# Expert rows for four strips of 32 tokens instead of two of 64, with a v ring of 8 buffers, then 12

**Profile.** How to read it: one execution, slowest core, us unless ns; L and a number is a source line. 1 busy time by engine, 2 the same in 40 slices (tenths; PEclk the granted TensorE clock), 3 DMA queues, 4 the chain that set the end, 5 groups by cost and what they waited for, 6 DMA issues and landing times.

```text
span 1882.7 us, 19791 instructions
## 1 busy us (share of the span) xinstructions
PE 1402.9 (75%) x5470; PEld 640.0 (34%) x5470; DVE 1223.2 (65%) x3431; ACT 547.6 (29%) x1467; POOL 1068.1 (57%) x1082
## 2 busy tenths in 40 slices
PE   8999998976876798765799566656666666767665
PEld 5444444532443354322244232323232333332111
DVE  1015453377666677766766688878787888898643
ACT  2112542243434454422122122232222232223201
POOL 3020000057566657776656777776777777677773
PEclk9999999987988888887899888888887888887778
DMA  9999996789899979999999999999999999999996
GB/s 328 369 359 371 372 350 234 246 286 405 333 403 384 376 283 402 401 401 396 385 404 360 401 409 409 409 410 409 409 409 409 409 409 409 400 394 409 408 409 242
DMA packets 226141, 706.48 MB, mean 375 GB/s; under 512 B 21152, under 2 KB 46656, under 8 KB 226008
## 3 DMA queue, kind: packets, MB, share of 16 engines
q0 software_dynamic: 166912, 612.40, 83.8%
q1 hardware_dynamic: 59120, 92.82, 14.1%
HBM read 700.65 MB, written 72.61 MB: 411 GB/s over the span
## 4 chain that ended last, share of the span: by engine, by line
DMA 37%; PE 26%; issue 16%; POOL 10%; DVE 9%; ACT 2%; SPq 0%; DVEq 0%; POOLq 0%; ACTq 0%
DMA XS<-in_peer_u_dram,e_all 18%; DMA arena<-in_peer_u_dram,e_all 7%; DMA WR<-in_peer_v_dram,arena 6%; POOL WR L659 6%; PE bank L947 5%; PE bank L1059 4%; PE bank L1076 4%; PE bank L1175 3%; PE bank L1154 3%; DMA GT<-in_peer_u_dram,e_all 3%; POOL XS L659 2%; DVE XS L1463 2%; POOL arena L659 2%; PE bank L1196 2%; DMA WR<-out_dram 1%
## 5 line engine op out<-in xcount | busy, mean ns | idle before, releaser
L1059 PE MATMUL bank<-WR,arena 128*64 128x512 f32 x1728 | 513.8, 739 | 222.8 <-DMA WR<-in_peer_v_dram,arena 220.2
L659 POOL DMA_INDIRECT WR<-in_peer_v_dram,arena x432 | 423.3, 980 | 200.1 <-issue 137.1
L659 POOL DMA_INDIRECT XS<-in_peer_u_dram,e_all x258 | 276.0, 1070 | 210.4 <-DVE e_all L1432 75.0
L1059 PEld LDWEIGHTS bank<-WR,arena 128*64 128x64 f32 x1728 | 147.4, 167 | 535.5 <-issue 506.4
L781 ACT ACTIVATE wS<-gelus 64x2 f32<-64x2 f32 x512 | 102.9, 201 | 711.8 <-DVE gelus L1490 707.3
L1463 DVE SCALAR_TENSOR_TENSOR XS<-XS,bank 128x1024 f32<-128x1024 f32 x144 | 174.4, 1220 | 74.4 <-DMA XS<-in_peer_u_dram,e_all 70.7
L1463 DVE SCALAR_TENSOR_TENSOR GT<-GT,bank 128x1024 f32<-128x1024 f32 x126 | 152.6, 1220 | 77.6 <-DMA GT<-in_peer_u_dram,e_all 75.0
L1463 DVE SCALAR_TENSOR_TENSOR XS<-XS,GT 128x1024 f32<-128x1024 f32 x114 | 138.3, 1226 | 91.6 <-DMA XS<-in_peer_u_dram,e_all 90.1
L659 POOL DMA_INDIRECT arena<-in_peer_u_dram,e_all x128 | 127.7, 998 | 40.5 <-issue 37.7
L659 POOL DMA_INDIRECT GT<-in_peer_u_dram,e_all x126 | 120.2, 954 | 46.9 <-issue 30.9
L1463 DVE SCALAR_TENSOR_TENSOR arena<-arena,bank 128x1024 f32<-128x1024 f32 x90 | 109.9, 1221 | 11.7 <-DMA arena<-in_peer_u_dram,e_all 8.8
(11 more groups left out here) (234 smaller groups left out, 2118.6 us busy)
## 6 DMA issues: line engine op xcount, KB each, us to landing
out_dram<-in_cache_a_k_dram POOLq DMA_DIRECT2D x8, 4064.0 KB, 51.3
out_dram<-in_cache_a_v_dram POOLq DMA_DIRECT2D x8, 4064.0 KB, 52.5
WR<-in_w_in_dram SPq DMA_DIRECT2D x8, 2048.0 KB, 24.0
GT<-in_w_peer_q_dram SPq DMA_DIRECT2D x14, 1024.0 KB, 13.2
WR<-in_w_out_dram SPq DMA_DIRECT2D x6, 2048.0 KB, 18.6
WR<-in_peer_v_dram,arena POOLq DMA_INDIRECT x432, 13.9
WR<-in_w_branch_a_dram SPq DMA_DIRECT2D x6, 1024.0 KB, 8.8
WR<-in_w_branch_b_dram SPq DMA_DIRECT2D x6, 1024.0 KB, 12.3
```

What stands on the lines that cost most here:

```text
L659: nc.gpsimd.indirect_dma_start(dst, None, table, bass.IndirectOffsetOnAxis(ap=idx, axis=0))\
L1059: last = nc.tensor.matmul(b[c][R * j:R * j + R, :], diag[p // QUAD % 4][:, s % 4, :], V[V_AT[s]][:, c * CHUNK:(c + 1) * CHUNK], start=Fals ...
```

**Starting point.**

| what | value |
|---|---|
| median of 3 runs | 1891.31 us (1891.1 to 1901.58) |
| the profiled execution | 1884.75 us, span 1882.7 us |
| TensorE busy | 1402.9 us (75%), granted clock 0.871 |
| VectorE busy | 1223.2 us (65%) |
| ScalarE busy | 547.6 us (29%) |
| GpSimd busy | 1068.1 us (57%) |
| DMA over the span | 706.48 MB, mean 375 GB/s |
| q0, the gathers and the copies that GpSimd starts | 612.40 MB, 83.8% of the DMA engines' span |
| chain that ended last | DMA 37%, TensorE 26%, issue 16%, GpSimd 10%, VectorE 9%, ScalarE 2% |

**Reference program.**

```python
def expert_block(args):                    # xb (128, 1024), eb and gb (128, 128)
    xb, eb, gb = args
    u = jnp.take(u_tab, eb, axis=0)
    act = gelu(jnp.einsum('cd,ced->ce', xb, u))
    v = jnp.take(v_tab, eb, axis=0)
    return jnp.einsum('ce,ced->cd', gb * act, v)

y = h + peer(RMSNorm(h))                   # then the final RMSNorm
```

**Patch.** A gather of `v` now holds four experts for 32 tokens (`G = 4`, `R = 32`). `regroup` makes 4 x 4 copies of 32 partitions instead of 2 x 2 of 64, for the indices of each head and for the weights of each quad. The diagonal tile has 4 x 32 columns instead of 4 x 64. TensorE waits for four landed gathers, then runs its eight matmuls in four strips of 32 output partitions, and a `v` buffer is released with the three others of its group. The ring of `v` has 8 buffers up to quad 80 and 12 from there; before it had 8, 10 from quad 56 and 12 from quad 80.

```diff
--- before.py
+++ after.py
@@ -40,7 +40,7 @@
 SLOT0, LAG = 29, 2


-G = 2
+G = 4
 R = P // G
 NHEADS = TILES * PH
 UQ = (TILES * SLOTS + DEC) // QUAD
@@ -236,7 +236,7 @@


 UR, VR = 8, 12
-WIDER_U, WIDER_V, WIDEST_V = 44 * QUAD, 56 * QUAD, 80 * QUAD
+WIDER_U, WIDEST_V = 44 * QUAD, 80 * QUAD


 def u_buffer(s):
@@ -245,9 +245,7 @@

 def v_buffer(s):

-    if s < WIDER_V:
-        return s % 8
-    return (s - WIDER_V) % 10 if s < WIDEST_V else (s - WIDEST_V + 10) % 12
+    return s % 8 if s < WIDEST_V else (s - WIDEST_V) % 12


 U_AT, U_FILL, U_OLD = ring(TILES * SLOTS + DEC, u_buffer)
```

**Estimate beforehand.** The prediction took the gathers, with DMA engines full, to bound the peer phase. From 1891 us it added 14 for ScalarE's copies and 3 for the ring, less 8 for TensorE's saving: 1900 us, range 1868 to 1945.

**Effect.** Slower: a run takes 0.56% more time than it did.

| | kernel before | changed kernel |
|---|---|---|
| median of 18 runs each | 1896.56 us (1889.07 to 1904.68) | 1907.64 us (1898.82 to 1914.28) |
| ratio | | 1.0056, 95% interval 1.0039 to 1.0072 |
| profiled execution, its span | 1884.75 us, 1882.7 us | 1911.05 us, 1908.8 us |
| granted clock of TensorE | 0.871 | 0.775 |

The change costs 0.56%, about 11 us. The two profiles stand 26 us apart, mostly because the one of before is a run 12 us under its median; their difference is used for where time is lost, the medians for how much. A line of the changed kernel has a number lower by two than the same line before.

A forecast was written before the change was run, and what follows sets the result against it.

The forecast's parts named there:

- the gathers set the pace late: Peer phase: DMA engines full, 409 GB/s at 1200 to 1400 us; the change moves only work beside the gathers.
- ScalarE's copies as the main loss, in the early slots, 14 us: Regrouping, 4 to 16 copies, 2.5 us more per quad; about 0.3 us lasting delay in each of 46 attention slots.
- ScalarE's chain with VectorE's maxima: Early attention slots: ScalarE stands in a chain with VectorE's maxima, 147.1 us of waits; lasting delay expected there.
- The ring with buffers that come free in fours, 3 us: Eight-buffer v ring frees four at once; GpSimd's 24.0 us of waits about double, mostly absorbed by transfers in flight: 3 us.
- The strips, 8 us given back: TensorE's quad matmuls, four column strips at once instead of two: saving in the early slots gives back perhaps 8 us.
- The price that the prediction read: TensorE's eight matmuls per quad of v, read as 3.68 us, of which some may go with four strips.
- The strongest way to the other side: Attention slots limited by TensorE, not ScalarE: strips shorten them 0.6 us each, 28 us, ending at 1863 us; faster 0.17.
- The two wrong terms: Early slots: 3 us lost to the v ring freeing four buffers at once, 8 us given back by TensorE's strips.

The follow-up runs named there:

- run 12: Not a run's label: part of "a run 12 us under its median", the profiled execution of the unchanged kernel before, 1884.75 us against its median of 1896.56 us.

**Why the prediction was right, and where its sum was not.**

The forecast was 1900 us from 1891, a small loss within 1%, with a range of 1868 to 1945 us. Measured were 1907.64 us against 1896.56, ratio 1.0056. The loss is the rest of three effects, which lie mainly in the slots where attention runs beside the expert gathers: ScalarE's 16 small copies cost 0.85%, a ring of `v` whose buffers come free in fours costs 0.64% alone and 0.84% with TensorE's wait for four gathers, and four strips of matmuls, with the smaller diagonal, give back 1.1%.

1. That the gathers set the pace late, and that nothing done beside them counts there, was right. Between 1200 and 1400 us the kernel moved 409 GB/s before and 407 after, although TensorE's busy time fell from 120.50 to 98.64 us and ScalarE's rose from 53.83 to 114.31. With the small copies put only into the late slots of the kernel before, the ratio was 1.0012 (0.9996 to 1.0028).

2. ScalarE's copies as the main loss, in the early slots, 14 us: right in place and size. With the small copies alone on the kernel before, the time rose by 10.9 us (1911.14 against 1900.24), though they took only 2.41 us per quad there and 3.36 us in the changed kernel. With them put back to four in the changed kernel (which then gathers wrong rows, but as many), its ratio fell from 1.0056 to 0.9971, 0.85% or 16 us. The prediction looked for the delay in ScalarE's chain with VectorE's maxima; that wait fell from 147.1 to 100.9 us, and the delay showed one step on. Between 420 and 1000 us TensorE stood 36.2 us for ScalarE to empty the transposed probabilities, 26.1 us with the small copies alone, 11.9 us before and 10.7 us with the four copies put back. The program gives TensorE its work in a fixed order, so the quads' matmuls behind it come late, and with them the buffers; that last link is argued from the plan and not tested.

3. The ring with buffers that come free in fours, 3 us, "mostly absorbed by transfers in flight": this term was too small by a factor of four. With only the new ring and the release in fours, the kernel before took 1908.67 us against 1896.96, 11.7 us more (ratio 1.0064, 1.0040 to 1.0087); with TensorE's wait for four gathers as well, 1914.18 against 1900.24, 13.9 us more. The prediction went by the total of GpSimd's waits for TensorE, 24.0 us, and expected it to double. It rose by only 3.0 us (to 27.0) in the run with ring and release: a wait total does not hold the cost. It misleads the other way too: with TensorE's wait for four gathers alone, its total wait for `v` gathers rose from 62.7 to 94.9 us, and the time by 2.5 us, within the noise (ratio 1.0010, 0.9986 to 1.0033). In the early slots the DMA engines are not always full (between 560 and 740 us a share of 0.95 with 360 GB/s before, 0.93 with 347 GB/s in the run with ring and release). The reading that fits, argued and not tested, is that a late gather leaves a gap there, and that GpSimd's pace of 1.25 us a gather, against the 1.28 us that its bytes take at 409 GB/s, leaves almost nothing to catch up with.

4. The strips, 8 us given back: this too was mis-sized. With the ring, the fours and the old four copies in both, the kernel with four strips stood at 0.9971 and the one with two at 1.0084: 1894.28 against 1914.18 us, 20 us. The diagonal of half the size, 0.29 us in place of 0.42, is in these 20 us; no run parts the two. The prediction gave its 8 us no working. The rows give one: the quads' matmuls took 198.02 us of TensorE between 400 and 1000 us with two strips and 125.92 us with four, 72 us less, so between a quarter and a third of what TensorE saved came out as time.

The price that the prediction read was right by luck. It took a timeline row of 3.68 us with eight matmuls for a whole quad. A quad leaves 16 such records, since each of its eight float32 matmuls shows as two, so the row was half of one; but it also ran at a granted clock of 0.52 (1515 to 1520 us). In a view of TensorE alone from 1500 to 1530 us, the two halves of the quad ahead of it, at a clock of 0.90 (1505 to 1515 us), took 1.94 us each:

```profile
1505.46 1.94 PE L1059 MATMUL bank<-WR,arena 128*64 128x512 f32 x8 [1.12 <-DMA WR<-in_peer_v_dram,arena]
1508.02 1.94 PE L1059 MATMUL bank<-WR,arena 128*64 128x512 f32 x8 [0.61 <-DMA WR<-in_peer_v_dram,arena]
```

A whole quad takes 3.65 us at the full clock in two strips and 1.92 us in four. The strongest way to the other side, strips that shorten the early slots by 28 us, was real and had some 20 of its 28 us; the two losses outweighed it. The two wrong terms, 9 to 11 us too little for the ring and 12 too little for the strips, cancelled. The near hit of the sum, 9 us forecast and 11 measured, was luck in these two terms: the measured ones give 16 + 14 - 20 = 10 us.

The page TensorEngine Tiling (Array Packing) of the Trainium skill says, under "When to Use Tiling", that a stationary operand with a free dimension of 32 makes four column tiles and one of 64 makes two. This trace agrees for float32: 1.92 us against 3.65.

5. TensorE's clock, which the prediction left out, was a real rival: the granted clock fell from 0.871 to 0.775, and between 1200 and 1400 us from 0.84 to 0.67, a larger part of the time at 1.2 GHz instead of 2.4. It is not the cause of the loss: with the four copies put back the clock stayed at 0.774 and the kernel was 0.3% faster than before; with the small copies alone the clock was 0.865 and the kernel 0.6% slower. That it cost nothing is not shown: a quad of four strips took 3.64 us at a clock of 0.50 (1522 to 1526 us) and 1.92 us at the full clock, so the 20 us of the strips are what was left after it, and no run held the clock up. It fell where TensorE was less busy. The page TensorE: Matmul & The Clock Gate of the Trainium skill says so in its Part 1, under "What's actually happening": "activity releases the throttle". The rows agree, busy 120.50 us at 0.84 and 98.64 us at 0.67.

What stays open: whether TensorE's wait for four gathers costs anything (ratio 1.0010, 0.9986 to 1.0033), what the lower clock costs, how much of the 1.1% is the smaller diagonal, and why 16 small copies of ScalarE took 0.95 us less in one arrangement than in another.

**What to carry to other kernels.**

Here finer strips for one engine were paid by others. Count the small instructions and the coarser release of buffers that such a change brings, and price them in the stage where the bottleneck engine is not always full; in the full stage the small copies cost almost nothing here (ratio 1.0012). Do not price a ring by its total of waits, but by how much later each buffer comes free for the issue that it holds up. When a timeline row is used as a price, check that its count is the whole unit of work, and at which clock it ran.

**What the runs showed that was not expected.**

- Sixteen ScalarE copies of 32 x 1 took 3.36 to 3.38 us in the changed kernel, where no two have the same pair of source and destination partitions, and 2.40 to 2.42 us in the run with small copies alone, where each pair comes twice in a row, though the mean of one is 200 and 192 ns. Whether the repeated pair is the reason was not isolated.
- Four float32 column strips took 53% of the time of two for the same product (1.92 against 3.65 us, full clock), so at these shapes the strips run almost wholly side by side.
